# Decoder block on one core: router weights in the mixer, split biases, projection at pair 4

## Chip, core and metric

One core of a Trainium2 chip runs the whole block in one launch. The metric is device time in microseconds, the median of three runs. Times of single steps come from one profiled execution.

## What is computed

One decoder layer over 256 tokens of width 1024, in f32: a mixer (retention with 8 heads beside a pooling branch), a mixture of experts in which each token takes 4 of 32, and an embedding gate. Only the last two are touched:

```python
logits = xt @ w_router + b_router            # (256, 32)
top_val, top_idx = lax.top_k(logits, 4)
top_w = softmax(top_val)
# per expert e, on the tokens that chose it:
gate, up = split(x_e @ w_gate_up[e] + b_gate_up[e])   # (., 1024) each
gate = minimum(gate, 7); up = clip(up, -7, 7)
act = (up + 1) * gate * sigmoid(1.702 * gate)
y += top_w * (act @ w_down[e] + b_down[e])
# afterwards:
x = x + sigmoid(rms_norm(x) @ w_ple_gate) * (p @ w_ple_proj)
```

## The kernel before

The program is written per engine; semaphores order the engines, and each engine works in the order of its own code.

The mixer runs in column blocks of 512. Weights arrive in chunks of 1 MB through six ring slots, issued by SP. Each piece is split by ACT (L1002) and DVE (L1248) into a high and a low part of a shorter type (fp32r), so that three single-pass matmuls stand for one f32 matmul. ACT also issues some small loads; its copies and casts run in the order of its code.

After the mixer comes the router. PE transposes x (L566), ACT and DVE turn that into hT, and eight f32 matmuls (two instructions each) multiply it by the router weights, which ACT loads after the last branch was read (L1091, L1092), behind the expert weights that SP has begun to load. DVE then finds the top four (L1395 to L1407), PE counts ranks (after `mask_ready`), and DVE builds one-hot matrices for the first experts (L1437).

The experts run in 16 pairs, two experts side by side, each with up to 64 token slots. For each pair PE does in this order: the bias (`up_bias`, f32 matmuls with two rows that select the expert's bias row, L559), gate_up in eight chunks of the 1024 rows (four quarters, each two ring slots of 2 MB), the scatter of the pair before, transposes of the scatter weights (L844) and of the activation (L825), the gather of the next pair's tokens, and down. Beside it DVE makes the one-hots of the next pair and the weighted ones (L1437, L1447), clamps gate and up when gate_up is done (L1460, L1461), forms the activation (L1465, L1469), adds the scattered result to x (L1480) and reads the gather (L1456). ACT applies the sigmoid (L1119), loads the next pair's two bias rows (L1098), copies the transposed activation (L1124) and the result of down (L1128).

SP loads the weights (L475): a pair is 12 transfers of 2 MB into six slots of 2 MB, each issued when PE has used the slot. The first pair is loaded in 1 MB chunks (L465), partly into buffers other than the ring; one of them, in hT, only after the router matmuls.

Pair 8 has three additional steps behind its down stage, in which PE does nothing else: `route_rest` transposes the routing weights and counts tokens (DVE reads at L1425 to L1429), `project_ple` multiplies p by the projection (DVE copies at L1498), `output_bias` adds the down biases (L1503). Three loops and single pairs make up the sixteen: pair 0, pairs 1 to 7, pair 8, pairs 9 to 14, pair 15. After them come the embedding gate and the final norm.

Of the kernel before, what the change touches and what calls it, by code (L numbers as in the profile page):

```python
# [12 lines left out]
P = 128  # L13
SEQ, D = 256, 1024
TILES = SEQ // P
KD = D // P
# [26 lines left out]
REST_PAIR = PAIRS // 2  # L43
# [37 lines left out]
SEL = XI + HEADS  # L81
POOLM = SEL + P
# [6 lines left out]
class ExpertSemaphores:  # L89


    def __init__(self, sem, tag):
# [3 lines left out]
        self.bias_loaded = sem(tag + "_bias_loaded")  # L96
# [36 lines left out]
def build(nc, t):  # L133
    ctx = ExitStack()
    with ctx:
# [25 lines left out]
        small, = sb("small", [P, 64])  # L161

# [44 lines left out]
        bias_rows = B[5][0:2, :]  # L207
        bias_rows_first = B[0][0:2, :]
# [26 lines left out]
        w_router = piece(KD * N_EXPERTS).rearrange("p (k e) -> p k e", k=KD)  # L235
        b_router = piece(N_EXPERTS)
# [15 lines left out]
        vec_loaded, early_loaded, const_loaded = map(sem, ("vec_loaded", "early_loaded", "const_loaded"))  # L252
        router_loaded, late_loaded = sem("router_loaded"), sem("late_loaded")
# [161 lines left out]
        def _(sp):  # L415
# [83 lines left out]
            for row in range(2):  # L499
                sp.dma_start(bias_rows_first[row:row + 1, :], t["b_gate_up"][0, row:row + 1, :]).then_inc(first.bias_loaded, 16)  # L500
# [56 lines left out]
        def _(pe):  # L557
# [222 lines left out]
            up_bias(first, 0, range(0, 3), bias_rows_first)  # L780
# [4 lines left out]
            up_bias(first, 0, range(3, 4), bias_rows_first)  # L785
# [70 lines left out]
            def project_ple():  # L856

                pe.wait_ge(first.os_ready, REST_PAIR + 1)
# [8 lines left out]
                for i in range(4):  # L867
                    n, tile = i // 2, i % 2
                    if i == 1:
                        pe.wait_ge(route_ready, 1)  # L870
# [24 lines left out]
            def pair_steps(pair, is_first=False, is_last=False, has_rest=False):  # L895
# [29 lines left out]
            with pe.Fori(1, REST_PAIR) as pair:  # L925
# [63 lines left out]
        def _(act_eng):  # L989
# [28 lines left out]
            e.dma_start(const[:, EARLY:], t["const"][:, EARLY:]).then_inc(const_loaded, 16)  # L1018
            split_hi(ahead(-1))
# [29 lines left out]
            read_block(4, v, ACT.Copy)  # L1049
            copies_qk(0)  # L1050
# [14 lines left out]

            silu_block(8)
# [10 lines left out]

            e.dma_start(b_down, t["b_down"][0]).then_inc(late_loaded, 16)
# [16 lines left out]
            def load_bias(s, experts):  # L1095

                for h, ex in enumerate(experts):
                    e.dma_start(bias_rows[h:h + 1, :], t["b_gate_up"][0, bass.ds(ex, 1), :]).then_inc(s.bias_loaded, 16)  # L1098
# [32 lines left out]
            load_bias(first, (2, 3))  # L1131
# [10 lines left out]
            with e.Fori(1, REST_PAIR) as pair:  # L1142
                inner_pair(pair)
            inner_pair(REST_PAIR)
            e.wait_ge(pT_psum, 1)
            nc.scalar.copy(pT, bank_cols(4, 2)).then_inc(pT_ready, 1)
            with e.Fori(REST_PAIR + 1, PAIRS - 1) as pair:
# [481 lines left out]
```

## Time and profile before

| | |
|---|---|
| median of 3 runs | 1283.8 us (1283.5 to 1287.62) |
| the profiled execution | 1294.33 us, its span 1292.5 us |
| PE busy | 1219.5 us (94%), granted clock 0.957 on average |
| DVE, ACT, POOL busy | 383.1, 202.0, 8.3 us |
| read from HBM | 455.07 MB, 353 GB/s over the span |
| mixer and router, up to the first expert matmul | 296.56 us |
| experts, up to the last scatter | some 960 us |

Matmuls count as busy from start to modelled end, so a busy PE may still be waiting in part. A window tells what each engine did in a stretch, the clock that TensorE was granted (1.00 is 2.4 GHz, 0.50 is 1.2 GHz), the mean share in which the 16 DMA engines were busy, and the GB/s that they moved. A timeline merges like instructions that follow each other; in brackets stands how long the engine was idle before them and what released it. The times of the trace run from the start of the span.

### The profile page before, as it was taken

How to read it: one execution, taken by the hardware profiler on the slowest of the kernel's cores; microseconds unless marked ns; L12 is line 12 of the kernel's file. 1: busy time of each engine (PE TensorE's matmuls, PEld its weight loads, DVE VectorE, ACT ScalarE, POOL GpSimd, SP SyncE). 2: the span in 40 equal slices, each digit the busy share in tenths (PEclk: the TensorE clock that was granted, in tenths of full speed). 3: DMA queues.
4: the chain of work that ended last, by engine and by line, in shares of the span. 5: the costliest groups of instructions: out<-in, count | busy, mean ns of one | idle time of the engine just before them, and what ended most of it. 6: DMA issues, size and time to landing. Idle time of an engine off the chain costs nothing.

```text
span 1292.5 us, 13525 instructions
## 1 busy us (share of the span) xinstructions
PE 1219.5 (94%) x5404; PEld 612.8 (47%) x5405; DVE 383.1 (30%) x587; ACT 202.0 (16%) x266; POOL 8.3 (1%) x19
## 2 busy tenths in 40 slices
PE   7999999969999999999999899999999999899987
PEld 6888888834443434343434344334344343434335
DVE  6955666521221303030312212202212030303036
ACT  5354444320100000010100000000000000001024
POOL 0000000000000000000000000000000000000000
PEclk9999999979999999999999999899999999999998
DMA  9754355866899999999999999869999999999970
GB/s 363 265 177 163 119 203 188 323 243 277 327 404 423 430 426 417 425 425 421 426 414 417 430 412 427 352 283 426 427 415 428 418 430 407 407 418 429 428 281 33
DMA packets 56621, 456.59 MB, mean 353 GB/s; under 512 B 5406, under 2 KB 6860, under 8 KB 30316
## 3 DMA queue, kind: packets, MB, share of 16 engines
q1 hardware_dynamic: 54320, 451.99, 85.2%
q10 hardware_dynamic: 2268, 4.14, 0.9%
q8 instruction: 23, 0.38, 0.1%
q14 instruction: 10, 0.08, 0.0%
HBM read 455.07 MB, written 1.05 MB: 353 GB/s over the span
## 4 chain that ended last, share of the span: by engine, by line
PE 74%; DMA 14%; DVE 9%; issue 1%; ACT 1%; SPq 0%; DVEq 0%; POOLq 0%; POOL 0%; ACTq 0%
PE ps L559 74%; DMA ring<-in_w_gate_up 12%; DMA B<-in_b_router 2%; DVE B L1469 2%; DVE x L1480 2%; DVE B L1460 2%; DVE B L1465 2%; DVE B L1461 2%; PE ps L566 1%; SPq L475 0%; DMA x<-in_x 0%; DVE over_xn L1257 0%; ACT B L1128 0%; ACT over_hT L1010 0%; PE ps L825 0%
## 5 line engine op out<-in xcount | busy, mean ns | idle before, releaser
L559 PE MATMUL ps<-ring,B 128*64 128x512 f32 x3024 | 685.5, 613 | 14.2 <-DMA ring<-in_w_gate_up 12.7
L559 PEld LDWEIGHTS ps<-ring,B 128*64 128x64 f32 x3024 | 223.7, 141 | 463.6 <-issue 459.8
L1460 DVE TENSOR_SCALAR B<-ps 128x1024 f32<-128x1024 f32 x16 | 19.6, 1225 | 667.5 <-PE ps L559 667.5
L559 PE MATMUL ps<-w_split,over_hT 128*128 128x512 f32 x544 | 173.8, 396 | 2.9 <-DVE w_split L1248 2.7
L1248 DVE TENSOR_TENSOR w_split<-ring,w_split 128x1024 fp32r<-128x1024 f32 x88 | 105.9, 1223 | 72.2 <-ACT w_split L1002 70.3
L559 PEld LDWEIGHTS ps<-w_split,over_hT 128*128 128x128 f32 x544 | 103.0, 191 | 24.7 <-issue 3.1
L559 PE MATMUL ps<-w_split,over_xn 128*128 128x512 f32 x288 | 113.1, 393 | 0.0
L1002 ACT CAST w_split<-ring 128x1024 fp32r<-128x1024 f32 x88 | 91.2, 1054 | 105.3 <-PE ps L559 105.0
L1119 ACT ACTIVATE B<-B 128x1024 f32<-128x1024 f32 x16 | 16.9, 1056 | 570.4 <-DVE B L1460 570.4
L559 PE MATMUL ps<-B 128*128 128x512 f32 (+3 forms) x288 | 92.0, 493 | 1.9 <-ACT B L1128 1.2
L559 PE MATMUL ps<-B,xn 128*128 128x128 f32 x512 | 73.9, 311 | 13.3 <-DVE x L1480 13.3
L559 PEld LDWEIGHTS ps<-B,xn 128*128 128x128 f32 x512 | 70.9, 222 | 18.2 <-issue 17.3
L559 PE MATMUL ps<-B,const 2*128 2x512 f32 (+3 forms) x136 | 67.7, 640 | 1.1 <-DVE x L1503 1.1
L559 PEld LDWEIGHTS ps<-B 128*128 128x128 f32 (+2 forms) x288 | 42.0, 183 | 48.1 <-issue 46.8
L1128 ACT COPY B<-ps 128x1024 f32<-128x1024 f32 x16 | 16.2, 1012 | 292.9 <-PE ps L559 292.9
L559 PE MATMUL ps<-w_split,over_B 128*128 128x512 f32 x224 | 61.6, 390 | 0.0
L559 PEld LDWEIGHTS ps<-w_split,over_xn 128*128 128x128 f32 x288 | 54.9, 190 | 11.6
L1480 DVE TENSOR_TENSOR x<-x,ps 128x512 f32<-128x512 f32 x64 | 44.0, 688 | 23.7 <-PE ps L559 16.8
L559 PEld LDWEIGHTS ps<-w_split,over_B 128*128 128x128 f32 x224 | 41.8, 188 | 8.5
L559 PEld LDWEIGHTS ps<-B,const 2*128 2x128 f32 (+2 forms) x136 | 25.2, 199 | 40.2 <-issue 40.2
L1456 DVE TENSOR_TENSOR B<-ps,vecs 128x512 f32<-128x512 f32 x32 | 22.1, 691 | 44.7 <-PE ps L559 44.1
L825 PE MATMUL ps<-const,B 128*128 128x128 f32 x128 | 23.6, 310 | 11.5 <-DVE B L1469 11.5
(140 smaller groups left out, 384.4 us busy)
## 6 DMA issues: line engine op xcount, KB each, us to landing
ring<-in_w_gate_up SPq DMA_DIRECT2D x120, 2048.0 KB, 13.5
ring<-in_w_down SPq DMA_DIRECT2D x60, 2048.0 KB, 15.9
ring<-in_w_in SPq DMA_DIRECT2D x28, 1024.0 KB, 5.1
ring<-in_w_gate_up SPq DMA_DIRECT2D x12, 1024.0 KB, 9.7
ring<-in_w_branch SPq DMA_DIRECT2D x8, 1024.0 KB, 7.0
ring<-in_w_down SPq DMA_DIRECT2D x6, 1024.0 KB, 13.2
ring<-in_w_out SPq DMA_DIRECT2D x4, 1024.0 KB, 4.9
ring<-in_w_ple_gate SPq DMA_DIRECT2D x4, 1024.0 KB, 16.3
```

Of the source, the lines that this page charges most:

```text
L559: return pe.matmul(out, lhsT, rhs, start=start, stop=stop, skip_group_check=True)
L825: last = pe.transpose(ps[:, half, j * P:(j + 1) * P], gate[:, half * N + j:(half + 1) * N:4], ident)
L1002: nc.scalar.copy(w_split[:, p % PIECES, 0, :], piece_of(p)).then_inc(hi_ready, 1)
L1119: nc.scalar.activation(sig, gate, ACT.Sigmoid, scale=ALPHA).then_inc(s.sig_ready, 1)
L1128: nc.scalar.copy(slot_rows, two_banks(bank)).then_inc(s.os_ready, 1)
L1248: post(ve.tensor_tensor(w_split[:, p % PIECES, 1, :], piece_of(p), w_split[:, p % PIECES, 0, :].bitcast(F32), ALU.subtract), lo_ready)
L1456: step(ve.tensor_tensor(hg[:, 4 * b:4 * b + 4, :], bank_cols(6 + b, 4), across(g, P), ALU.mult), s.hg_ready)
L1460: step(ve.tensor_scalar(gate, two_banks(0), LIMIT, None, ALU.min), s.gate_ready)
L1461: step(ve.tensor_scalar(up, two_banks(2), LIMIT, -LIMIT, ALU.min, ALU.max), s.up_read)
L1465: step(ve.scalar_tensor_tensor(up, up, 1.0, gate, ALU.add, ALU.mult))
L1469: step(ve.tensor_tensor(gate[:, columns], up[:, columns], sig[:, columns], ALU.mult), s.act_ready)
L1480: step(ve.tensor_tensor(z, z, ps[:, SUM_BANKS[i], :], ALU.add), s.acc_done)
```

## The change

The router weights and their bias get a buffer of their own and are loaded by ACT in the mixer, after the pooled copies, ahead of `b_down`. ACT loads all 32 bias rows of gate_up twice early in the mixer (partitions 0 to 31 and 32 to 63, 256 KB each); ACT casts all 64 rows, DVE subtracts to leave the low part in the second 32. Per pair, DVE fills a selector, 64 x 128, with one column of a stacked identity for each expert, between its clamp and its activation; `up_bias` then is four single-pass matmuls over 64 rows in place of four f32 ones over two, and waits for the selector. ACT's bias loads in each pair and SP's two for the first pair go. The embedding projection moves from pair 8 to pair 4; routing rest and output bias stay in pair 8. The loops become pairs 1 to 3, 5 to 7 and 9 to 14.

```diff
-REST_PAIR = PAIRS // 2
+EMBED_PAIR, REST_PAIR = PAIRS // 4, PAIRS // 2
...
+        router, = sb("router", [P, (KD + 1) * N_EXPERTS])
+        bias_split = ctx.enter_context(nc.sbuf_tensor("bias_split", [P, 2 * D], F32R))
+        sel = ctx.enter_context(nc.sbuf_tensor("sel", [P, P], F32R))
...
-        bias_rows = B[5][0:2, :]
-        bias_rows_first = B[0][0:2, :]
+        bias_raw = B[5][0:2 * N_EXPERTS, :]
+        bias_all = bias_split[0:2 * N_EXPERTS, :]
+        bias_lo = bias_split[N_EXPERTS:2 * N_EXPERTS, :]
...
@@ SP
             sp.wait_ge(branch_read, 4)
-            for row in range(2):
-                sp.dma_start(bias_rows_first[row:row + 1, :], t["b_gate_up"][0, row:row + 1, :]).then_inc(first.bias_loaded, 16)
             load_fine(17)
...
@@ PE
-            def up_bias(s, pair, banks=range(4), rows=bias_rows):
-                pe.wait_ge(s.bias_loaded, 32 * pair + 32)
+            def up_bias(s, pair, banks=range(4)):
+                pe.wait_ge(s.sel_ready, pair + 1)
                 for n in banks:
-                    mm(ps[:, n, :], const[0:2, SEL:SEL + P], rows[:, n * N:(n + 1) * N], True, False)
+                    mm(ps[:, n, :], sel[0:2 * N_EXPERTS, :], bias_all[:, n * N:(n + 1) * N], True, False)
...
             def project_ple():
-                pe.wait_ge(first.os_ready, REST_PAIR + 1)
+                pe.wait_ge(first.os_ready, EMBED_PAIR + 1)
+                pe.wait_ge(first.hg_ready, 2 * (EMBED_PAIR + 2))
...
             def output_bias():
                 pe.wait_ge(late_loaded, 32)
+                pe.wait_ge(first.os_ready, REST_PAIR + 1)
+                pe.wait_ge(route_ready, 1)
                 for i in range(4):
                     n, tile = i // 2, i % 2
-                    pe.wait_ge(ple_read, i + 1)
...
                 down(first, pair, 6 if is_last else 4)
+                if has_embedding:
+                    project_ple()
+                    pe.wait_ge(ple_read, 4)
                 if has_rest:
                     route_rest()
-                    project_ple()
                     output_bias()
                     pe.wait_ge(bias_read, 4)
...
@@ ACT
             e.dma_start(const[:, EARLY:], t["const"][:, EARLY:]).then_inc(const_loaded, 16)
+            for part in range(2):
+                e.dma_start(bias_raw[part * N_EXPERTS:(part + 1) * N_EXPERTS, :], t["b_gate_up"][0]).then_inc(bias_loaded, 16)
...
             read_block(4, v, ACT.Copy)
+            e.wait_ge(bias_loaded, 32)
+            nc.scalar.copy(bias_all, bias_raw).then_inc(bias_hi, 1)
             copies_qk(0)
...
+            e.dma_start(w_router, t["w_router"][0].rearrange("(k p) n -> p k n", p=P)).then_inc(router_loaded, 16)
+            e.dma_start(b_router, t["b_router"].to_broadcast([P, N_EXPERTS])).then_inc(router_loaded, 16)
             e.dma_start(b_down, t["b_down"][0]).then_inc(late_loaded, 16)
...
             e.wait_ge(branch_read, 4)
-            e.dma_start(w_router, t["w_router"][0].rearrange("(k p) n -> p k n", p=P)).then_inc(router_loaded, 16)
-            e.dma_start(b_router, t["b_router"].to_broadcast([P, N_EXPERTS])).then_inc(router_loaded, 16)
...
                 sigmoid(first, pair)
-                load_bias(first, (2 * pair + 2, 2 * pair + 3))
                 read_actT(first, pair)
...
@@ DVE
             split_lo(ahead(5))
+            dve.wait_ge(bias_hi, 1)
+            step(ve.tensor_tensor(bias_lo, bias_raw[N_EXPERTS:, :], bias_lo.bitcast(F32), ALU.subtract), bias_ready)
             dve.wait_ge(qkT_psum, 8)
...
+            def select_bias(s, experts):
+                for h, e in enumerate(experts):
+                    (step if h else post)(ve.tensor_scalar(sel[0:2 * N_EXPERTS, h * BLOCK:(h + 1) * BLOCK], ones[0:2 * N_EXPERTS, 0:BLOCK],
+                                                           const[0:2 * N_EXPERTS, bass.ds(e + EYE, 1)], None, ALU.mult),
+                                          s.sel_ready if h else order[0])
...
                 clamp(first, pair)
+                if not is_last:
+                    select_bias(first, (2 * pair + 2, 2 * pair + 3))
                 activate(first, pair)
...
-    nc = bacc.Bacc("TRN2", target_bir_lowering=False, num_devices=1)
+    nc = bacc.Bacc("TRN2", target_bir_lowering=False, num_devices=1, dynamic_dma_scratch_size=1024)
```

`post` issues an operation and goes on, `step` also waits for its end.

## Rows read from the trace of the kernel before

**Rows 1.** The page's 40 equal slices: busy share of the DMA engines.

```profile
DMA  9754355866899999999999999869999999999970
```

**Rows 2.** Windows, clamp to clamp: busy per engine (count), clock, DMA share, GB/s.

```profile
377.32:436.68 59.36, 56.37 (x251) 22.42 (x252) 11.62 (x21) 3.24 (x4) 0.00 (x0) 0.97 1.01 426
...
495.39:555.64 60.25, 57.93 (x251) 23.97 (x252) 11.62 (x20) 3.24 (x4) 0.00 (x0) 0.94 1.00 420
...
794.55:869.93 75.38, 71.51 (x285) 27.95 (x286) 18.19 (x33) 3.83 (x5) 0.00 (x0) 0.93 0.80 334
...
1110.03:1169.39 59.36, 57.66 (x251) 23.58 (x252) 11.62 (x21) 3.24 (x4) 0.00 (x0) 0.94 0.98 411
1169.39:1229.16 59.77, 56.44 (x251) 22.45 (x252) 10.88 (x16) 3.24 (x4) 0.00 (x0) 0.97 1.01 429
```

**Rows 3.** Waits in the whole span: us in total, times, longest.

```profile
PE ps L559 <- DMA ring<-in_w_gate_up: 12.7, 11, 1.9
```

**Rows 4.** One 2 us window in the down stage of pair 3.

```profile
515.39:517.39 2.00, 2.00 (x12) 0.64 (x10) 0.00 (x0) 0.00 (x0) 0.00 (x0) 1.00 0.87 229
```

**Rows 5.** Timeline 242 to 300: start, us, engine, operation, idle before, releaser.

```profile
247.59 0.60 ACTq L1092 DMA_DIRECT2D B<-in_b_router  x1
...
275.97 5.91 PE L559 MATMUL ps<-hT,B 128*32 128x256 f32 x16 [9.86 <-DMA B<-in_b_router]
...
282.60 7.08 PE L559 MATMUL ps<-B,const 2*128 2x512 f32 x12
...
287.80 0.23 DVE L1410 SCALAR_TENSOR_TENSOR B<-ps,B 128x64 f32<-128x64 f32 x1 [2.75 <-PE ps L559]
288.06 0.74 DVE L1437 TENSOR_SCALAR B<-const,B 128x64 f32<-128x64 f32 x4
...
289.62 6.10 PE L559 MATMUL ps<-B,xn 128*128 128x128 f32 x32
...
296.56 0.65 PE L559 MATMUL ps<-ring,B 128*64 128x512 f32 x2 [0.85 <-DVE B L1456]
```

**Rows 6.** Windows around the router, early in pair 1, after the rest.

```profile
270.81:275.97 5.16, 0.00 (x0) 0.00 (x1) 0.00 (x0) 1.31 (x2) 0.00 (x0) 0.50 0.85 330
...
276.20:300.90 24.70, 23.27 (x82) 12.44 (x82) 7.44 (x31) 1.82 (x3) 0.00 (x0) 0.70 0.13 44
...
357.00:359.60 2.60, 2.60 (x16) 0.89 (x14) 0.00 (x0) 0.00 (x0) 0.00 (x0) 1.00 0.78 202
...
834.60:850.90 16.30, 16.30 (x50) 5.23 (x50) 1.04 (x4) 0.00 (x0) 0.00 (x0) 0.72 0.10 22
```

**Rows 7.** Timeline 428 to 500, an ordinary pair.

```profile
443.63 4.03 PE L559 MATMUL ps<-B,xn 128*128 128x128 f32 x32 [0.95 <-DVE x L1480]
...
447.59 13.95 PE L559 MATMUL ps<-ring,B 128*64 128x512 f32 x64
...
461.47 3.82 PE L559 MATMUL ps<-B,const 2*128 2x512 f32 x8
...
465.22 22.34 PE L559 MATMUL ps<-ring,B 128*64 128x512 f32 x96
```

**Rows 8.** Timeline of DVE in the mixer.

```profile
84.92 1.22 DVE L1310 TENSOR_TENSOR B<-B,const 128x1024 f32<-128x1024 f32 x1
```

**Rows 9.** Timeline 790 to 882, the pair with the routing rest.

```profile
819.24 1.01 ACT L1128 COPY B<-ps 128x1024 f32<-128x1024 f32 x1 [18.06 <-PE ps L559]
...
820.87 0.14 DVE L1429 CAST B<-B 1x1 int32<-1x1 f32 x1
...
828.87 0.69 DVE L1498 COPY B<-ps 128x512 f32<-128x512 f32 x1 [1.02 <-PE ps L559]
...
833.50 7.16 PE L559 MATMUL ps<-B,const 2*128 2x512 f32 x8 [1.11 <-DVE x L1503]
```

**Rows 10.** Timeline and 2 us window after the last pair.

```profile
1258.83 2.39 PE L566 MATMUL ps<-const,x 128*128 128x128 f32 x16 [2.42 <-DVEq L411]
...
1260.00:1262.00 2.00, 1.89 (x10) 1.39 (x9) 1.70 (x4) 2.00 (x6) 0.00 (x0) 0.56 0.00 0
```

More of the change, by code:

```diff
@@ L80 @@
 XI = ZETA + HEADS
-SEL = XI + HEADS
-POOLM = SEL + P
+EYE = XI + HEADS
+POOLM = EYE + N_EXPERTS
 N_CONST = POOLM + 3 * len(WINDOWS) * P
@@ L95, in __init__ @@
         self.hg_ready = sem(tag + "_hg_ready")
-        self.bias_loaded = sem(tag + "_bias_loaded")
+        self.sel_ready = sem(tag + "_sel_ready")
         self.gate_ready = sem(tag + "_gate_ready")
@@ L234, in build @@
         count_top_f = piece(1)[0:1, :]
-        w_router = piece(KD * N_EXPERTS).rearrange("p (k e) -> p k e", k=KD)
-        b_router = piece(N_EXPERTS)
+        w_router = router[:, 0:KD * N_EXPERTS].rearrange("p (k e) -> p k e", k=KD)
+        b_router = router[:, KD * N_EXPERTS:]
         logitT = piece(SEQ)[0:N_EXPERTS, :]
@@ L779, in _ @@
             last.then_inc(logits_psum, 1)
-            up_bias(first, 0, range(0, 3), bias_rows_first)
+            up_bias(first, 0, range(0, 3))
             pe.wait_ge(mask_ready, 1)
@@ L784, in _ @@
             mm(ps[:, 4, N_EXPERTS:2 * N_EXPERTS], ones, mask[:, 0, :], False, True).then_inc(route_psum, 1)
-            up_bias(first, 0, range(3, 4), bias_rows_first)
+            up_bias(first, 0, range(3, 4))
             def gather(s, pair):
@@ L888, in output_bias, with pair_steps @@
                 pe.wait_ge(late_loaded, 32)
+                pe.wait_ge(first.os_ready, REST_PAIR + 1)
+                pe.wait_ge(route_ready, 1)
                 for i in range(4):
                     n, tile = i // 2, i % 2
-                    pe.wait_ge(ple_read, i + 1)
                     mm(ps[:, SUM_BANKS[i], :], combT[:, tile * P:(tile + 1) * P], b_down[:, n * N:(n + 1) * N],
                        True, True).then_inc(bias_psum, 1)
-            def pair_steps(pair, is_first=False, is_last=False, has_rest=False):
+            def pair_steps(pair, is_first=False, is_last=False, has_rest=False, has_embedding=False):
                 if not is_first:
@@ L924, in _ @@
             pair_steps(0, is_first=True)
-            with pe.Fori(1, REST_PAIR) as pair:
+            with pe.Fori(1, EMBED_PAIR) as pair:
+                pair_steps(pair)
+            pair_steps(EMBED_PAIR, has_embedding=True)
+            with pe.Fori(EMBED_PAIR + 1, REST_PAIR) as pair:
                 pair_steps(pair)
@@ L1064, in silu_block @@
                                          scale=rstd[:, i:i + 1]).then_inc(sig_g, 1)
+            e.wait_ge(bias_ready, 1)
             silu_block(8)
@@ L1130, in _ @@
             sigmoid(first, 0)
-            load_bias(first, (2, 3))
             read_actT(first, 0)
@@ L1141, in _ @@
             e.dma_start(w_proj, t["w_ple_proj"][0].rearrange("(c p) n -> p c n", p=P)).then_inc(proj_loaded, 16)
-            with e.Fori(1, REST_PAIR) as pair:
+            with e.Fori(1, EMBED_PAIR) as pair:
                 inner_pair(pair)
-            inner_pair(REST_PAIR)
+            inner_pair(EMBED_PAIR)
             e.wait_ge(pT_psum, 1)
             nc.scalar.copy(pT, bank_cols(4, 2)).then_inc(pT_ready, 1)
-            with e.Fori(REST_PAIR + 1, PAIRS - 1) as pair:
+            with e.Fori(EMBED_PAIR + 1, PAIRS - 1) as pair:
                 inner_pair(pair)
@@ L1154, in body @@
                 e.wait_ge(first.scattered, 4 * PAIRS)
-                load_bias(more, (ex, ex))
                 sigmoid(more, j)
@@ L1161, in skipped @@
             def skipped():
-                for s, n in ((more.bias_loaded, 32), (more.sig_ready, 1), (more.actT_ready, 2), (more.os_ready, 1)):
+                for s, n in ((more.sig_ready, 1), (more.actT_ready, 2), (more.os_ready, 1)):
                     e.sem_inc(s, n)
@@ L1389, in _ @@
                                       across(vecs[:, G_FFN + 2 * j:G_FFN + 2 * j + 2], SEQ), ALU.mult), hT_ready)
+            select_bias(first, (0, 1))
             step(ve.memset(logit[:, :, N_EXPERTS:], BIG))
@@ L1480, in accumulate, with pair_steps @@
                     step(ve.tensor_tensor(z, z, ps[:, SUM_BANKS[i], :], ALU.add), s.acc_done)
-            def pair_steps(pair, is_first=False, is_last=False, has_rest=False):
+            def pair_steps(pair, is_first=False, is_last=False, has_rest=False, has_embedding=False):
                 if not is_last:
@@ L1492, in pair_steps @@
                     read_gather(first, pair + 1)
-                if has_rest:
-                    read_route()
+                if has_embedding:
                     for i in range(4):
@@ L1498, in pair_steps @@
                         step(ve.tensor_copy(ple[:, tile, n * N:(n + 1) * N], ps[:, SUM_BANKS[i], :]), ple_read)
+                if has_rest:
+                    read_route()
                     for i in range(4):
@@ L1511, in per_turn @@
                 return {s.onehot_ready: 1, s.sw_ready: 1, s.gate_ready: 1, s.up_read: 1, s.acc_done: 4,
-                        s.act_ready: 2, s.hg_ready: 2, s.st_ready: 1, order_sem: 3 + 3 + 1}
+                        s.act_ready: 2, s.hg_ready: 2, s.st_ready: 1, s.sel_ready: 1,
+                        order_sem: 3 + 3 + 1 + 1}
             turn = per_turn(first, vec_order)
@@ L1522, in inner_pairs @@
                         own(s).leave(end - begin)
-            inner_pairs(1, REST_PAIR)
+            inner_pairs(1, EMBED_PAIR)
+            pair_steps(EMBED_PAIR, has_embedding=True)
+            inner_pairs(EMBED_PAIR + 1, REST_PAIR)
             pair_steps(REST_PAIR, has_rest=True)
@@ L1534, in body @@
                     own(s).n, own(s).base = 0, j * n
+                select_bias(more, (e, e))
                 make_onehot(more, (e, e), (low, low + BLOCK))
@@ L1600, in constants @@
     for h in range(2):
-        c[h, SEL + h * BLOCK:SEL + (h + 1) * BLOCK] = 1.0
+        c[h * N_EXPERTS:(h + 1) * N_EXPERTS, EYE:EYE + N_EXPERTS] = np.eye(N_EXPERTS)
     pos = np.arange(SEQ)
```

6 lines of the change are left out of this document (1 added, 5 removed).

## Prediction

> **What bounds the kernel now.** I read the page's slices first [rows 1]: from about the eleventh slice on (32.3 us each) the DMA engines stand at nine tenths or more but for a dent in the middle, and PE is busy for 94% of the whole span, so the expert stage has two candidates. The windows per expert pair, from clamp to clamp, separate them [rows 2]. An ordinary pair takes some 59 to 61 us and moves 411 to 429 GB/s with the sixteen DMA engines at a share of 0.98 to 1.01. A pair needs 2 experts x 12 MiB = 25.17 MB of weights; at 427 GB/s that is 58.9 us. PE is busy for 56 to 58 us of the same pair. So the transfers bound the ordinary pair and PE has under 3 us to spare, some of which is the wait for the ring: 12.7 us in 11 waits, 1.15 us each [rows 3]. The reader should take from this that work taken off PE in an ordinary pair is paid out as a longer wait for the ring.
>
> There is a second loop of nearly the same length. The ring has six slots of 2 MB. After the last two gate_up blocks of a pair land, PE uses them, the clamp and activation follow on DVE, then the gather, then the first two down blocks; only then are two slots free again. Where the gather too ran at half clock (PE busy 57.9 us instead of 56.4) the queue ran dry at that place: the 2 us window at 515.39 moved 229 GB/s [rows 4], and that pair took 60.25 us [rows 2]. The six pairs of this kind (clock 0.94, from 495.39 to 1110.03) average 60.2 us, the seven others (0.97, from 377.32 to 1169.39) 59.35. So an addition to the chain from clamp to gather is paid nearly in full.
>
> Three places are outside this balance. Before the experts PE sits idle for 9.86 us for the router weights, whose bias was issued at 247.59 and was there 28 us later, behind expert weights [rows 5]; meanwhile the granted clock falls to 0.50, the lower of its two levels, 1.2 of 2.4 GHz [rows 6]. In pair 8, with the routing rest, the embedding projection and the output bias, the pair takes 75.38 us at 334 GB/s [rows 2]; the DMA stands at 22 GB/s for 16.3 us [rows 6]. And early in pair 1 there is a small hole at 357 us [rows 6].
>
> **Router weights loaded in the mixer.** They go to a buffer of their own, so no wait comes with them. ACT issues them some 90 us earlier, where the DMA is idle half of the time [rows 1], and the DMA issues of ACT (0.60 us for one [rows 5]) stand there in a queue that waits for PE anyway: nothing. What is removed is 9.86 us of idle time [rows 5]. The 16 router matmuls then run at once. They took 5.91 us, mostly at half clock [rows 5]. At full clock 64 instructions on 64 columns of weights, which run in twos, take 13.95 us [rows 7], 0.43 us for 512 columns moved; with 256 columns 16 take 3.4, so 2.5 are saved. The first bias matmuls shrink (next part): the twelve that took 7.08 us with the routing matmuls among them made DVE wait 2.75 us for the ranks [rows 5]; the matmul work left there is some 0.7 us, so 2.0 are saved, and 0.8 more because the gather no longer waits for the fourth bank (the one-hots were ready at 288.06 + 0.74, the gather started at 289.62 [rows 5]). Sum 15.2 us. The gather itself took 6.10 us at half clock against 4.03 in an ordinary pair [rows 5, 7]: between 0 and 2.1 more, since PE now has small work in place of a long idle stretch; I take 0.9. Together **16.1 us** (15.2 to 17.3) earlier than 296.56 for the first expert. Are the weights there? The DMA worked off its backlog by about 276 and then moved 44 GB/s until 301 [rows 6]; the first expert would start near 280.5, and the one chunk that waits for the router matmuls is issued near 270 and used last. So the whole gain holds. The DMA then starts refilling 16 us earlier, and as the later stage is bound by it, the end comes earlier by as much.
>
> **The biases.** Removed: per pair eight f32 matmul instructions with 2 rows, 3.82 us, and the half clock that follows them (the next 96 matmuls take 22.34 us, where 64 of their kind took 13.95 and 96 would take 20.9: 1.4 lost) [rows 7], and two small loads of ACT. Added: four single-pass matmuls with 64 rows. The trace has none with 64 rows; between bounds of 0.23 us each (three split matmuls of the mixer start every 0.68 us) and 0.43 (one f32 instruction) I take the first, as the type is the same: 1.1 us with the start. PE is 2.7 us faster per pair, 4.1 if the clock stays up. In an ordinary pair this is worth nothing: the ring is the bound, the wait grows from 1.15 to about 5.3 us per pair. Since slots land 4.9 us apart (2.1 MB at 427 GB/s) and a quarter of gate_up takes two slots and 7.0 us, it splits in two, some 2.4 us before the third quarter and 2.9 before the fourth. Only the hole at 357 us (2.6 us at 202 GB/s, 1.4 us lost [rows 6]) closes: **1.2 us**.
>
> Preparing them lies in the mixer. ACT copies 64 x 2048 (2.0 us, the free size of two 128x1024 casts) before its four copies of q; these are wanted only by the transposes of k, a column block of 48 matmuls (10.9 us) later, so the cover is over 5 us. DVE subtracts 32 x 2048 (2.3 us) before the product at 84.92 [rows 8], wanted by the scores, one column block later. Both nothing; without cover 4 us. The 0.5 MB load follows the const load in ACT's queue, 1.2 us of DMA, while the ring still holds several chunks: nothing. SP loses two issues ahead of an expert chunk: nothing.
>
> **The selector** is the price. DVE makes it between clamp and activation, two 64x64 tensor_scalar, on the chain named above. Four 128x64 operations of the same kind take 0.74 us (288.06 in [rows 5]), so 0.37, with the address and the wait for the second 0.45 (bounds 0.25 and 0.8). Of this the slack of the clean pairs hides some. I charge 0.35 in each of 14 loops: **+4.9 us** (2.5 to 9), and 0.5 for pair 0, whose hole at the start of down grows.
>
> **The embedding at pair 4.** Count from the end of down in pair 8, 819.1. The read of its result ends at 820.25, then come four transposes, a copy, eight matmuls, and the last of four copies at 828.87 + 0.69 [rows 9]. PE passes at about 829.6, 10.5 us after down. With the new bias 1.1 gate_up starts at 11.6, the first slots are free at 18.7, DMA data flow at 19.7. The queue runs dry 15.5 after down (834.6 [rows 6]). So pair 4 loses 4.2 us of DMA, 5.8 if the clock falls. In pair 8 there remain the routing (its last DVE step at 820.87 + 0.14 [rows 9]) and four output-bias matmuls: 821.1 + 3.5 + 0.85 for the last read, 6.3 after down, gate_up at 7.4, data at 15.5 or, with the clock low after these 32-row matmuls as now (7.16 us for the bias at 833.50 [rows 9]), 17.1. Loss 0 to 1.6. The old loss was 16.3 x (1 - 22/427) = 15.5. Sum of the new ones 4.2 to 7.4, taken as 5.2: **10.3 us** gained. The extra waits of the move (hg, os, p, its weights) are over by then; 1 MB for the projection is issued after pair 0, three pairs ahead. What is late next in both is the ring itself.
>
> **The clock.** By this trace the PE waits for the ring, up to 1.9 us [rows 3], let the clock stand; a wait of 2.42 us at 1256.4 followed by a few transposes was followed by half clock [rows 10]; 9.86 us idle was too [rows 6]. The new waits of 2.4 and 2.9 us are between. A fall at the last quarter would cost up to 1.7 us on the chain, less 0.3 of slack. I charge such a fall, 1.4, in a quarter of 12 pairs: **+4 us** (0 to 17).
> The Trainium skill, "TensorE: Matmul & The Clock Gate", section "HAM oscillation — how this bites in real kernels", tells of a kernel in which each wait for a DMA let the clock drop, so every group of matmuls started slow. By that rule the bias edit turns against itself; this trace agrees for the long idle stretches and not for the waits of under 2 us.
>
> **Sum** against the profiled span: 1292.5 - 16.1 - 1.2 + 0.5 - 10.3 + 4.9 + 4.0 = 1274.3, 18.2 us less. The profiled execution took 1294.33 us, the median 1283.8; I take the same 18.2 from the median: 1265.6.
>
> **The rivals.**
> First, the clock stays up everywhere and the pairs fall to the pure transfer time: no charge of 4, and the six slow pairs gain 0.8 each, 4.8 us: 27 us, 1257. For it: the bias matmuls that slowed the clock are gone. Against it: PE is idle more.
> Second, the clock falls at the longer wait in every pair: 12 x 1.4 = 16.8 instead of 4: 5.4 us gained, 1278.
> Third, slower: as the second, and the selector's pause makes the gather run at half clock in every pair as well, on the same chain. The seven clean pairs lose 0.8 more, and without slack the fall costs 1.7 and the selector 0.8 in each of 14: 5.6 + 23.8 + 11.2 + 0.5 = 41 against 27.6 gained: 13 us slower, 1297. It decides from 2 us per pair on.
> Fourth, the move does not help: pair 4 loses as much DMA time as pair 8 saves, if the queue there is nearly empty when down ends. Then 10.3 go: 1276. Against it: the queue outlasts the end of down by 15.5 us in every pair, so each of two pauses has that reserve anew.
>
> **How the numbers follow.** Forecast (1259 to 1272) 0.55, first rival 0.15, second 0.12, third 0.08, fourth 0.10. The range 1252 to 1280 leaves out the third and some of the edges, under 2 in 10. 0.3% (3.9 us) is about what a measurement tells from no change. Slower by more: the third, 0.07. Within: parts of the second and third, 0.06. Faster: 0.87.
>
> **What would show it.** In the changed kernel's timeline the router matmuls should start near 266 and the first expert matmuls near 280; the windows of ordinary pairs should stay at 59 to 61 us with waits for the ring of about 5 us per pair; DMA holes of about 4 us in pair 4 and under 2 in pair 8; PE's clock at 1.00 after the bias matmuls. Pairs of 62 us, or half clock just behind the ring waits, would prove the forecast wrong; pairs under 59 would show the chain, not the transfers, as the bound.

## The result and the profile after

The changed kernel takes 1281.25 us, the median of 20 runs (1276.24 to 1284.99), the kernel before 1286.78 over 20 runs beside them (1283.5 to 1291.58): ratio 0.9954 [0.9942, 0.9967], 5.5 us less. Forecast were 18.2 us less, and the time lies 1.25 us over the top of the range. The forecast counted from a median of three runs, 1283.8, which is 3.0 us under that of the twenty. The profiled execution took 1282.06 us, its span is 1280.2 us; PE is busy for 1167.5 us (1219.5 before) and has the more to wait.

The front of the kernel, from the timeline of TensorE in the changed kernel (in brackets the idle time before, and what ended it):

```profile
265.62 3.64 PE L562 MATMUL ps<-hT,router 128*32 128x256 f32 x16
...
270.07 0.96 PE L562 MATMUL ps<-bias_split,sel 64*128 64x512 f32 x3
...
274.37 6.51 PE L562 MATMUL ps<-B,xn 128*128 128x128 f32 x32 [0.61 <-DVE B L1452]
281.73 3.65 PE L562 MATMUL ps<-ring,B 128*64 128x512 f32 x16 [0.85 <-DVE B L1471]
```

The wait for the router weights is gone, and the first expert matmul starts at 281.73 instead of 296.56 [rows 5]: 14.8 us. Here ends the gain. The experts, first clamp to last, take 907.20 us, before 904.76. (The profiled execution before, 1294.33 us, lies above all its 20 timed runs, so the two traces differ by more than the two medians.) Windows of the changed kernel, clamp to clamp (pair 3, pair 4 with the embedding, pair 8 with the rest, pairs 10 and 13), and one in each of two DMA holes:

```profile
480.29:544.04 63.75, 56.51 (x247) 23.63 (x248) 12.03 (x22) 3.24 (x4) 0.00 (x0) 0.92 1.00 421
544.04:608.70 64.66, 59.77 (x267) 24.29 (x267) 14.78 (x26) 3.83 (x5) 0.00 (x0) 1.00 0.88 367
790.16:855.21 65.05, 60.54 (x261) 23.65 (x261) 15.84 (x31) 3.24 (x4) 0.00 (x0) 0.92 0.92 384
916.15:974.24 58.09, 52.42 (x247) 21.65 (x248) 12.03 (x22) 3.24 (x4) 0.00 (x0) 1.00 0.99 415
1094.61:1155.91 61.30, 55.51 (x247) 23.33 (x248) 12.02 (x22) 3.24 (x4) 0.00 (x0) 0.94 0.98 413
583.00:590.00 7.00, 7.00 (x34) 2.30 (x32) 0.00 (x0) 0.00 (x0) 0.00 (x0) 1.00 0.28 75
830.00:838.00 8.00, 8.00 (x40) 2.67 (x38) 0.00 (x0) 0.00 (x0) 0.00 (x0) 1.00 0.35 104
```

Pairs 4 and 8 together fall from 59.68 + 75.38 to 129.71, 5.3 us less; the twelve others (1 to 3, 5 to 7, 9 to 14) rise from 716.78 to 724.02, 7.2 us more. Where the clock stood at 1.00 a pair took 58 to 59 us, where it fell (0.97 to 0.92) 59.4 to 63.75. The two holes cost 7 x (1 - 75/427) = 5.8 and 8 x (1 - 104/427) = 6.1 us of transfers. The waits of TensorE in the changed kernel (us in total, times, longest), the second of them in the kernel before, and the timeline of pair 3 in the changed one:

```profile
PE ps L562 <- DMA ring<-in_w_gate_up: 48.9, 25, 4.2
PE ps L828 <- DVE B L1484: 19.8, 16, 1.3
```

```profile
PE ps L825 <- DVE B L1469: 11.5, 16, 0.8
```

```profile
487.82 5.56 PE L562 MATMUL ps<-B,xn 128*128 128x128 f32 x32 [0.96 <-DVE x L1495]
493.30 13.96 PE L562 MATMUL ps<-ring,B 128*64 128x512 f32 x64
507.19 1.19 PE L562 MATMUL ps<-bias_split,sel 64*128 64x512 f32 x4
508.31 13.96 PE L562 MATMUL ps<-ring,B 128*64 128x512 f32 x64
523.00 7.09 PE L562 MATMUL ps<-ring,B 128*64 128x512 f32 x32 [0.74 <-DMA ring<-in_w_gate_up]
534.34 9.57 PE L562 MATMUL ps<-ring,B 128*64 128x512 f32 x32 [4.25 <-DMA ring<-in_w_gate_up]
...
546.56 0.41 DVE L1343 TENSOR_SCALAR sel<-const 64x64 fp32r<-64x64 f32 x2
```

The ring waits, 12.7 us before [rows 3], are four times as long, and behind the longest the fourth quarter runs in part at half clock (9.57 us for what takes 7.09). In the span eleven fourth quarters stand behind a wait of 2.4 us or more, mostly 2.7; six of them took 8.5 to 9.6 us. Two third quarters, behind 1.99 and 2.12 us, took 8.79; none of the twelve quarters behind waits of up to 1.86 us fell. The last row is the selector, in the chain between clamp and activation; the wait for the activation grew from 11.5 to 19.8 us.

The gather, on the same chain, fell too: 5.54 to 5.56 us (first row) instead of 4.03 in six of the twelve ordinary pairs, before in five. Sorted by both, the pairs with neither fall took 58.1 to 58.9 us, those with a slow quarter alone 59.4 to 60.9, with a slow gather alone 60.8, with both 61.0 to 63.75. This sorts the pairs of one trace; no edit separates the two.

### The profile page after: what moved, and what is told of

It reads as the page before. It is cut to its first block, busy times and chain, and to the rows that moved or that the text cites. A ratio compares the mean times of both kernels' runs of the same rounds, so it can differ in the third digit from the quotient of the medians.

```text
span 1280.2 us, 13360 instructions
## 1 busy us (share of the span) xinstructions
PE 1167.5 (91%) x5340; PEld 604.9 (47%) x5341; DVE 391.9 (31%) x620; ACT 203.7 (16%) x267; POOL 8.9 (1%) x19
## 4 chain that ended last, share of the span: by engine, by line
PE 70%; DMA 18%; DVE 10%; issue 1%; SPq 0%; ACT 0%; DVEq 0%; POOLq 0%; POOL 0%
PE ps L562 69%; DMA ring<-in_w_gate_up 17%; DVE B L1484 2%; DVE x L1495 2%; DVE B L1480 2%; DVE B L1475 2%; DVE B L1476 2%; PE ps L569 1%; SPq L480 0%; DVE sel L1343 0%; DMA x<-in_x 0%; DVE over_xn L1262 0%; ACT over_hT L1018 0%; ACT B L1136 0%; PE ps L828 0%
## 5 line engine op out<-in xcount | busy, mean ns | idle before, releaser
L562 PE MATMUL ps<-ring,B 128*64 128x512 f32 x3024 | 677.1, 605 | 50.4 <-DMA ring<-in_w_gate_up 48.9
L562 PEld LDWEIGHTS ps<-ring,B 128*64 128x64 f32 x3024 | 226.4, 140 | 481.5 <-issue 477.9
L1127 ACT ACTIVATE B<-B 128x1024 f32<-128x1024 f32 x16 | 16.9, 1057 | 560.8 <-DVE B L1475 560.8
L828 PE MATMUL ps<-const,B 128*128 128x128 f32 x128 | 23.6, 310 | 19.8 <-DVE B L1484 19.8
L1471 DVE TENSOR_TENSOR B<-ps,vecs 128x512 f32<-128x512 f32 x32 | 22.1, 691 | 46.4 <-PE ps L562 45.8
L828 PEld LDWEIGHTS ps<-const,B 128*128 128x128 f32 x128 | 17.9, 210 | 26.2 <-DVE B L1484 26.2
L1132 ACT COPY B<-ps 128x512 f32<-128x512 f32 x32 | 18.7, 585 | 58.3 <-PE ps L828 56.1
```

The costliest lines, as they stand in the source:

```text
L562: return pe.matmul(out, lhsT, rhs, start=start, stop=stop, skip_group_check=True)
L828: last = pe.transpose(ps[:, half, j * P:(j + 1) * P], gate[:, half * N + j:(half + 1) * N:4], ident)
L1127: nc.scalar.activation(sig, gate, ACT.Sigmoid, scale=ALPHA).then_inc(s.sig_ready, 1)
L1132: nc.scalar.copy(B[2][:, half * N:(half + 1) * N], ps[:, half, :]).then_inc(s.actT_ready, 1)
L1471: step(ve.tensor_tensor(hg[:, 4 * b:4 * b + 4, :], bank_cols(6 + b, 4), across(g, P), ALU.mult), s.hg_ready)
```

## The experiments

Each run has its own runs of the kernel before on the same chip; where two chips are compared I use ratios (0.001 is 1.29 us). The forecast gave the largest doubtful gain to the move of the projection, so the parts came first.

**The router alone** (the kernel before with the early router weights):

```diff
+        router, = sb("router", [P, (KD + 1) * N_EXPERTS])
...
+            e.dma_start(w_router, ...)   # ahead of b_down
+            e.dma_start(b_router, ...)
```

> The kernel before with the router weights alone loaded in the mixer. If the 14.8 us that the changed kernel gained ahead of the first expert are kept and what it lost lies in its pairs (clock or selector theory), this is 15 us faster than before, with ordinary pairs of 59 to 60 us as before. If an earlier start is given back in the expert stage whatever the bias does, it is 6 us faster or less.

Measured: 1274.92 us, ratio 0.9912 [0.9894, 0.993], 11.3 us less: between the two expectations, and twice what the whole change gives. The rest of the change costs 5 to 6 us.

**Router and move**, with the old f32 bias of two rows: the edits of the diff at `EMBED_PAIR` on top of the last.

> The changed kernel with its bias part undone: router weights in the mixer and the projection at pair 4, the biases loaded per pair and added by f32 matmuls with two rows. Clock theory (the ring waits that the faster bias lengthens let TensorE fall to half clock) and selector theory (0.45 us on the chain in each pair): ordinary pairs 59 to 60 us, pair 4 and pair 8 together 10 us over two ordinary ones, 20 us faster than before and 14 faster than the changed kernel. If the bias part does no harm: within 3 us of the changed kernel.

Measured: 1280.72 us, 0.995 [0.9928, 0.9972], 4.9 us slower than the router alone and as fast as the changed kernel (0.9954), where the theories of clock and selector had it 14 us faster. Windows of pair 8 without the move, then of pairs 4 and 8 with it:

```profile
778.24:854.88 76.64, 72.77 (x285) 28.25 (x285) 18.19 (x33) 3.83 (x5) 0.00 (x0) 0.91 0.78 326
```

```profile
541.65:613.41 71.76, 67.34 (x271) 26.00 (x271) 14.36 (x25) 3.82 (x5) 0.00 (x0) 0.93 0.82 344
790.66:859.57 68.91, 64.81 (x265) 24.83 (x266) 15.45 (x30) 3.24 (x4) 0.00 (x0) 0.90 0.87 363
```

Over an ordinary pair of 59.3 us the one pause costs 17.3, the two 12.5 + 9.6 = 22.1. With the old bias each pause also ends in eight two-row matmuls at half clock, and I read the difference as that end being paid twice.

**Selector late**, **bias in f32** (two edits of the changed kernel, one each):

```diff
                 clamp(first, pair)
-                if not is_last:
-                    select_bias(first, (2 * pair + 2, 2 * pair + 3))
...
                     read_gather(first, pair + 1)
+                    select_bias(first, (2 * pair + 2, 2 * pair + 3))
```

```diff
-  mm(ps[:, n, :], sel[0:2 * N_EXPERTS, :], bias_all[:, n * N:(n + 1) * N], True, False)
+  mm(ps[:, n, :], sel[0:2 * N_EXPERTS, :].bitcast(F32), bias_all[:, n * N:(n + 1) * N].bitcast(F32), True, False)
```

> The changed kernel with the selector made after the gather is read, off the chain from clamp to gather. Selector theory: 0.4 us less in each of 14 pairs, 5 to 6 us faster than the changed kernel. Clock theory: the ring waits stay as long, TensorE still falls in half of the pairs behind the wait for the fourth quarter, within 2 us of the changed kernel.

> The changed kernel with the same 64-row bias matmuls run as f32, so that they take about 3.5 us of PE instead of 1.1; selector and loads unchanged, the f32 sum equal up to rounding. Clock theory: the ring waits shrink from 3.9 us per pair to about 1.3, the falls behind them go, ordinary pairs 58.5 to 59.5 instead of 60.3, 8 to 15 us faster than the changed kernel although PE has more work. Selector theory: no faster than the changed kernel (within 2 us). If 64 rows of f32 let the clock fall as two rows did, the first quarter runs slow as before, at no price.

Measured: selector late 1275.62 us, 0.99 [0.9872, 0.9929], 5.6 us under the changed kernel by the medians and 6.9 by the ratios; PE's wait for the activation falls from 19.8 to 11.6 us in 16, as before the change. The selector's price is near the forecast (4.9). The f32 bias: 1281.52 us, 0.9956 [0.9939, 0.9974], nothing gained, where the clock theory had 8 to 15 us. A pair of that kernel in the timeline of TensorE:

```profile
506.37 3.70 PE L562 MATMUL ps<-bias_split,sel 64*128 64x512 f32 x8
510.00 21.01 PE L562 MATMUL ps<-ring,B 128*64 128x512 f32 x96
533.71 8.78 PE L562 MATMUL ps<-ring,B 128*64 128x512 f32 x32 [2.70 <-DMA ring<-in_w_gate_up]
```

The 96 matmuls behind 64-row f32 ones run at full clock, where two-row ones were followed by 22.34 us [rows 7]. But in this pair, as in some others, the wait in front of the fourth quarter and the fall behind it are still there: PE now reaches it 1.3 us earlier than before and waits for the same transfer.

**Projection back in pair 8**, with the change as it is and with the late selector (the `EMBED_PAIR` edits undone):

```diff
-                if has_embedding:
-                    project_ple()
-                    pe.wait_ge(ple_read, 4)
                 if has_rest:
                     route_rest()
+                    project_ple()
```

> The changed kernel with the embedding projection put back into pair 8, between the routes and the output bias, as in the kernel before; early router and single-pass bias stay. The prediction's step (two short pauses lose less than the one long): slower than the changed kernel by 5 to 10 us. Rival, from the run with the router and the move alone, which was 6 us slower than the router alone: the two pauses cost more than the one, and the time falls by 3 to 6 us.

> The changed kernel with the selector made behind the read of the gather (off the chain from the clamp to the activation) and with the projection back in pair 8. If the two costs are separate they add: the selector gives 5.6 back, as measured by itself, and the projection what it gives by itself in the run beside this one (minus 10 to plus 6). By the prediction's step about 1280 to 1285; by the rival about 1270 to 1272, the fastest so far.

Measured: 1280.03 us, 0.9927 [0.991, 0.9944], and 1272.79 us, 0.9879 [0.9859, 0.9899]. Against the same kernels with the move (0.9954, 0.99) 3.5 and 2.7 us faster. The step of the forecast falls; the rival stands, at the low end of its 3 to 6 us. The timelines of the pauses, with the late selector: one pause in pair 8, then pair 8 alone with the move.

```profile
803.48 0.39 PE L884 MATMUL ps<-const,B 128*32 128x128 f32 x2
...
806.02 11.25 PE L562 MATMUL ps<-B 128*128 128x512 f32 x24 [0.67 <-ACT B L1147]
818.39 2.07 PE L562 MATMUL ps<-bias_split,sel 64*128 64x512 f32 x4 [1.12 <-DVE x L1514]
820.39 28.96 PE L562 MATMUL ps<-ring,B 128*64 128x512 f32 x128
```

```profile
809.71 0.39 PE L883 MATMUL ps<-const,B 128*32 128x128 f32 x2
...
811.77 3.67 PE L562 MATMUL ps<-B 32*128 32x512 f32 x8 [1.46 <-DVE B L1444]
816.57 2.07 PE L562 MATMUL ps<-bias_split,sel 64*128 64x512 f32 x4 [1.12 <-DVE x L1520]
818.56 29.52 PE L562 MATMUL ps<-ring,B 128*64 128x512 f32 x128
```

TensorE is off the ring for 16.9 us in the one, 8.9 in the other; without the projection more than half of the pause remains. In pair 4 it is 11.8. The gate_up bias takes 2.07 instead of 1.19 us in both rest pauses: half clock. One pause of pair 8 with the new bias costs 70.48 us for the pair; pairs 4 and 8 with the move 64.22 + 62.98. Over 58.73 (below) that is 11.8 and 9.7. The sum of the prediction reckons in lost transfers, so here are the holes: one pause with early and with late selector, then the two with the late one.

```profile
821.00:833.00 12.00, 11.69 (x46) 4.03 (x48) 2.00 (x8) 0.00 (x0) 0.00 (x0) 0.86 0.14 37
...
818.00:832.00 14.00, 13.61 (x52) 4.87 (x54) 2.06 (x9) 0.00 (x0) 0.00 (x0) 0.82 0.19 55
...
582.00:591.00 9.00, 9.00 (x44) 3.04 (x42) 0.00 (x0) 0.00 (x0) 0.00 (x0) 1.00 0.40 127
824.00:831.00 7.00, 7.00 (x36) 2.27 (x34) 0.00 (x0) 0.00 (x0) 0.00 (x0) 1.00 0.44 131
```

With the new bias one pause loses 12 x (1 - 37/427) = 11.0 and 14 x (1 - 55/427) = 12.2 us; two lose 11.9 (the changed kernel) and 6.3 + 4.9 = 11.2. In the holes of these traces, then, the move gains or loses about 1 us, and most of the 3 us that it costs in time is not there.

**Filler.** In front of the third and fourth quarter TensorE gets work on constants into a free bank (1.12 us for one matmul, 2.84 for three), on the changed kernel and on the one with late selector and projection back:

```diff
+                    if s is first and not is_fine(s, pair) and c in (4, 6):
+                        for _ in range(1 if c == 4 else 3):
+                            mm(ps[:, 6, :], tri, const[:, TRI:TRI + N], True, True)
                     if c % per == 0:
```

> The changed kernel with filler matmuls (128x128 by 128x512, f32, constants into a bank that is free at that point, about 0.85 us each): one ahead of the third quarter and three ahead of the fourth quarter of each pair's gate_up, so that TensorE has work where it now waits 0.7 to 2.7 us for the DMA ring. Nothing of the result changes. Clock theory (the falls behind these waits are what the ordinary pairs lose, about 1.5 us in each quarter that falls and about as much in the gather behind it): the ring waits in front of the third and fourth quarters go to nearly nothing, no quarter takes over 7.2 us, ordinary pairs go from 60.3 to 58.5 and the time falls by 12 to 20 us. Rival (the pairs are bound by the transfers, and the clock only takes time that would be waited anyway): quarters at full clock, but pairs stay at 60 and the time within 4 us of the changed kernel.

> The same with the filler matmuls in front of the third and fourth quarters. Clock theory: 10 to 20 us under the run without them (about 1255 to 1260 if that is at 1271). Transfer-bound rival: within 3 us of it.

Measured: 1284.21 us, 0.9952 [0.9934, 0.9971], no change; and 1266.65 us, 0.9823 [0.9806, 0.984], 6.1 us under the same kernel without filler (1272.79), with five runs between 1266.45 and 1266.97. Windows of the latter (pairs 4, 5 and 8) and a pair in its timeline:

```profile
537.36:596.10 58.74, 56.18 (x255) 22.57 (x256) 12.02 (x23) 3.24 (x4) 0.00 (x0) 1.00 1.01 428
596.10:655.84 59.74, 57.71 (x255) 24.16 (x256) 12.02 (x23) 3.24 (x4) 0.00 (x0) 0.97 1.00 424
775.13:848.75 73.62, 69.73 (x289) 27.41 (x290) 18.61 (x35) 3.82 (x5) 0.00 (x0) 0.98 0.86 358
```

```profile
1065.19 1.12 PE L562 MATMUL ps<-const 128*128 128x512 f32 x2
1067.11 7.09 PE L562 MATMUL ps<-ring,B 128*64 128x512 f32 x32 [0.80 <-DMA ring<-in_w_gate_up]
1074.13 2.84 PE L562 MATMUL ps<-const 128*128 128x512 f32 x6
1076.91 7.09 PE L562 MATMUL ps<-ring,B 128*64 128x512 f32 x32
```

With the wait filled the fourth quarter runs at full clock, and six of the fifteen periods are 58.5 to 58.8 us, at a DMA share of 1.01: this is the transfer time. So the falls behind the ring waits cost some 6 us there, not the 10 to 20 expected. On the changed kernel the filler also stands behind the two pauses, where the ring is full: those pairs took 68.79 and 67.50 us instead of 64.66 and 65.05, 6.6 us together.

**A square with filler.** Filler in all pairs but the first and those behind a pause; selector early or late, projection moved or back.

```diff
-                gate_up(first, pair)
+                gate_up(first, pair, filled=not is_first and not after_pause)
```

> The changed kernel with the selector made behind the read of the gather, and with the filler matmuls (one ahead of the third quarter, three ahead of the fourth) in every pair but the first and the two behind the pauses (5 and 9), where the queue of weights is full and a filler would only delay. With the clock held so, the move is priced without the clock's noise, against the run beside this one. By the pauses of the run with the late selector (64.2 and 63.0, 9.8 over two pairs of 58.73) and with the projection back (70.5, 11.7 over one): the move gains about 2, so 2 us under the run beside this one, about 1261. Rival: the move costs 3 us by itself, whatever the clock does: about 1266.

> The run with late selector, projection back and filler (1266.7), with no filler in the pair behind the pause. That pair goes from 73.6 to about 70.3 and the time to about 1263.3; nothing else changes. If the filler in that pair was covered by a wait: the same time as with it.

> The changed kernel with the same filler (not behind the pauses), selector where the change has it. Against the run with the late selector it prices the selector at a held clock: in the prediction's step 0.35 in each of 14 pairs, 4.9 us more. Rival: the pairs are bound by the transfers (58.73) and the selector's 0.4 us are covered at a held clock: within 1.5 us.

> The same with the projection back in pair 8. With the three runs beside it, it makes a square of two edits (selector early or late, projection moved or back) at a held clock. If the costs are separate: 4.9 over the run with late selector and projection back, and 2 over the run with early selector and the move; by the rival, 3 under that one.

| | moved | back |
|---|---|---|
| selector late | 1268.83 us, 0.9866 [0.9838, 0.9894] | 1264.81 us, 0.9825 [0.9796, 0.9854] |
| selector early | 1275.55 us, 0.9904 [0.9875, 0.9932] | 1275.86 us, 0.9906 [0.9879, 0.9933] |

Without the filler behind the pause, pair 8 of the late, back kernel takes 70.66 us instead of 73.62, as expected of it (70.3); the whole run, expected to gain as much, is no faster by ratio (0.9825 against 0.9823). The selector costs 4.9 us beside the move and 10.4 without it: the filler doesn't cover it. Part of that is clock again: the gather fell to half clock seven and six times in the traces with the early selector, three and five times with the late one. The move costs 5.3 us with the late selector, where 2 were expected the other way, and wins 0.3 with the early one; the intervals overlap in both. On the changed kernel this filler gains 6.4 us (0.9954 to 0.9904).

**No projection; pauses cut.** What a pause costs, and whether the clock in it takes the gain:

```diff
 # no projection (from the late, moved, filled kernel)
-                    project_ple()
-                    pe.wait_ge(ple_read, 4)
...
 # pauses cut
                     up_bias(first, pair)
+                if after_pause:
+                    pe.wait_ge(ple_read if pair == EMBED_PAIR + 1 else bias_read, 4)
...
+                    for _ in range(2):   # moved only
+                        mm(ps[:, 6, :], tri, const[:, TRI:TRI + N], True, True)
                     output_bias()
-                    pe.wait_ge(bias_read, 4)
```

> The kernel with late selector, filler and moved projection, with the projection left out altogether (its transposes, matmuls and copies; the output lacks the embedding term). Against the run with the projection moved (1268.8) it prices the pause at pair 4, against the one with it back (1264.8) the lengthening of the pause at pair 8. By the periods of the pairs: 5 us (63.95 less 58.73) and 6 us (70.7 less 64.5), so 1264 by the first and 1259 by the second; if these are the true costs the move is worth 1 us and the rest is clock. If the move loses by itself, it lies 9 or more under the moved one and 5 under the other: about 1260.

> The kernel with late selector, filler and moved projection; the waits for the copies that end a pause stand behind the next gate_up bias instead of ahead of it, and two filler matmuls stand in the wait for the routes in pair 8. Clock-in-the-pause theory (the clock falls in the rest pause, 0.92 in that pair, and output bias, gate_up bias and the first quarter run at half of it): pair 8 goes from 64.3 to 61.5 and pair 4 from 64.0 to 63, the time from 1268.8 to about 1264. Rival (each pause pays the drain of the queue of weights, whatever the clock): pair 8 stays over 63.5, the time within 2 us.

> The same wait moved, with the projection back in pair 8 (no filler in the pause: the projection's matmuls fill it). Pair 8 from 70.7 to 69.5 and the time from 1264.8 to 1263.7. With the run beside it: by the clock theory the move is worth nothing to 1 us here, by the rival it still loses 3 to 4.

Measured: without projection 1265.86 us, 0.9824 [0.9791, 0.9858], with runs from 1257.1 to 1269.37; pauses cut 1265.86 us moved, 0.9833 [0.9804, 0.9862], and 1265.11 us back, 0.9815 [0.9788, 0.9842]. By ratio the cut gives the moved kernel 4.2 us and the other 1.3, with overlapping intervals. Pairs 4 and 8 of the moved kernel with pauses cut:

```profile
538.90:603.45 64.55, 61.25 (x267) 25.81 (x267) 14.79 (x27) 3.82 (x5) 0.00 (x0) 0.97 0.93 387
784.40:846.52 62.12, 59.70 (x265) 25.06 (x265) 15.84 (x31) 3.24 (x4) 0.00 (x0) 0.97 0.97 400
```

Pair 8 fell from 64.32 to 62.12 us. Output bias and gate_up bias run at full clock there (3.69 and 1.20 us instead of 4.35 and 2.07), which is 1.5 us; the rest comes from the wait that was moved, and no run separates the two. Pair 4 went from 63.95 to 64.55, although gate_up started 0.9 us sooner after down: its gather fell to half clock (5.56 instead of 4.04 us). Leaving the projection out gains 5.4 us by ratio over the moved kernel (0.9866), about the 5 that its pause was expected to cost, and nothing over the one with the projection back (0.9825), where 5 to 6 were expected. Its pair 4 takes 58.60 us, but pairs of that run in which the clock fell take up to 61.75. Over the 46 runs of eight kernels with filler (all but the changed kernel with filler in every pair), with an offset for each kernel, a hundredth of mean granted clock goes with 10.9 us (standard error 1.4). At equal clock the move costs 1.4 us with the late selector, and wins 1.1 with the early one and 1.4 with pauses cut (standard error about 1.2 each); the projection costs 5.7 moved and 4.3 back. This is a correlation over runs, not an edit. The moved kernel had the lower mean clock in five of the six comparisons, by 0.002 to 0.0035.

## Why the prediction was wrong

Its steps against the trace and the runs:

- *Router, 16.1.* 14.8 in the trace, with router matmuls at 265.62 (forecast 266) and the first expert at 281.73 (280.5). The gather took 6.51 us, still at half clock, so the 0.9 credited for that was not gained. In time the early weights alone brought 11.3 us; the 16.1 also holds 2.8 for the smaller bias. Whether the idle time in the one trace before was longer than usual can't be told from it.
- *Biases, 1.2 less 0.5.* Right in the ordinary pairs: 1.19 us (1.1 forecast), nothing gained, the wait split before the third and the fourth quarter (0.7 to 2.1 and mostly 2.7, forecast 2.4 and 2.9). The small hole early in pair 1 closed, but from the clamp of pair 0 to that of pair 1 it took 53.47 us, before 52.92: the clock fell there behind a wait of 2.41 us. What the bias gives at the end of a pause was booked on the move.
- *Selector, 4.9.* Right in kind, and near in size: 5.6 to 6.9 us in the direct test, 4.9 to 10.4 in the others.
- *Embedding, 10.3: this step failed.* "In pair 8 there remain the routing ... and four output-bias matmuls ... Loss 0 to 1.6." The pauses of the changed kernel in pair 4 and pair 8:

```profile
571.57 7.13 PE L562 MATMUL ps<-B 128*128 128x512 f32 x16 [0.68 <-ACT B L1152]
579.83 1.18 PE L562 MATMUL ps<-bias_split,sel 64*128 64x512 f32 x4 [1.13 <-DVE B L1514]
580.94 27.69 PE L562 MATMUL ps<-ring,B 128*64 128x512 f32 x128
...
815.14 0.39 PE L883 MATMUL ps<-const,B 128*32 128x128 f32 x2
...
817.21 5.13 PE L562 MATMUL ps<-B 32*128 32x512 f32 x8 [1.47 <-DVE B L1444]
823.46 2.07 PE L562 MATMUL ps<-bias_split,sel 64*128 64x512 f32 x4 [1.12 <-DVE x L1521]
825.45 29.68 PE L562 MATMUL ps<-ring,B 128*64 128x512 f32 x128
```

  In pair 8 down ended at 815.1 and gate_up started at 825.45, 10.3 us on instead of 7.4: the clock fell in the pause, the output bias took 5.13 us (3.5), the gate_up bias 2.07 (1.1). The queue ran dry at about 830, 15 after down (15.5 forecast), and data flowed again at 835, not at 830.6. Loss 6.1. In pair 4 gate_up started as reckoned (11.8 us after down, forecast 11.6) and the clock stood at 1.00, for which the sum had a loss of 4.2; it was 5.8, mostly because the queue ran dry 14.5 us after down, not 15.5 (from 583 to 584 it moved 262 GB/s, then nothing). So the two lose 11.9, where 5.2 stood. And the single pause would not have stayed at 15.5: the shorter bias that ends it brought that pair from 75 or 76 us to 70 or 70.5 with no move at all. The sum credited the move with what the bias does. Rival four (the move does not help, 1276) is the nearest of the cases, and by another way than it named: the queue was not empty when down ended, but the two holes together lose as much as the one does with the new bias.
- *Clock, 4.0.* Too low. The fourth quarter fell behind six of eleven long waits, not in a quarter of the pairs, two third quarters fell as well, and the filler gives 3 to 7 us back (0.9927 to 0.9906 the least, 0.9879 to 0.9823 the most) where it doesn't stand behind the pauses of the changed kernel. The gather's falls, which the sum left to the third rival, came in six of the twelve ordinary pairs; of the six slow pairs that the prediction explains by them, one (from 615.32) had its gather at 4.03 us. The Trainium skill, "TensorE: Matmul & The Clock Gate", section "HAM oscillation — how this bites in real kernels", tells of a kernel in which each wait for a DMA was followed by a slow start. By that rule every pair would have fallen (rival two); in this trace the waits of 2.4 to 4.3 us did it in six of eleven cases.

Edit by edit, by ratios: router -11.3 us, new bias with late selector and projection back -4.2 (0.9912 to 0.9879), the selector into the chain +6.2 (to 0.9927), the move +3.5 (to 0.9954). The sum is -5.8 us, the result. The forecast had -16.1, +3.3 (bias, pair 0 and clock), +4.9 and -10.3 for these: the move alone is off by 13.8 us, more than the whole miss of 12.4; the bias, 7.5 better than forecast, makes up for part of it. The spread of the single differences is 2 to 4 us, so the sign of the move rests on six comparisons: 4.9, 3.5, 2.7, 5.3, -0.3 and 2.3 us. No one of them settles it, together they exclude the gain of 10. Why the moved kernel is mostly slower, when its holes lose no more, and why it mostly gets the lower clock, stays open.

The best version found is the early router with the new bias, the selector late, the projection left in pair 8 and the filler: 1264.81 us, ratio 0.9825 [0.9796, 0.9854]; with the pause cut 1265.11, no different.

## What to carry to other kernels

In a stage bound by transfers, price a pause by when the queue runs dry and when its first slot comes free again, with the clock that its small matmuls leave, and count the fixed part for each pause that a split makes. Where two edits shorten the same pause, give the gain to one only. An engine that gets less work waits longer; if that wait lets its clock fall, the work saved can come back as time, and useless work in the wait can pay.

## What was unexpected of the hardware

Two-row f32 matmuls (3.82 us) were followed by half clock in the ordinary pairs of the kernel before (in the one with the router alone not in two of them), 64-row f32 ones of the same number and length (3.70 us) were not. Waits of 2.7 us between streams of full matmuls were followed by half clock in about half of the cases, with no pattern that I could name. And 59.5 us of filler, 38.9 us more of busy TensorE in all (1202.1 against 1163.2 in the two profiled executions), made a kernel 6.1 us faster and its runs agree within 0.5 us.
